# The second layer's first projection computed tile by tile, with its weights loaded earlier, and some expert weights loaded later

**Trace summary.** One profiled execution on the slowest core, in us unless ns is written; L12 is line 12 of the kernel. 1 busy time (PEld: TensorE's weight loads), 2 busy tenths in 40 slices (PEclk: granted clock), 3 DMA queues, 4 the chain that ended last, 5 costly groups with the idle time before them and its releaser, 6 DMA issues.

```text
span 1485.3 us, 17395 instructions
## 1 busy us (share of the span) xinstructions
PE 1244.1 (84%) x6662; PEld 725.0 (49%) x6662; DVE 696.0 (47%) x1544; ACT 330.4 (22%) x663; POOL 259.2 (17%) x265
## 2 busy tenths in 40 slices
PE   3899998988995979999884899888799868899881
PEld 1456475455554534656442465644555544455440
DVE  3326466455344454464334157453744434344325
ACT  4411125310333111111113201343013311111112
POOL 4210110001001224333230008100000012333320
PEclk9899999999996989999997899999999879999996
DMA  9757430045207889999996711202650389999985
GB/s 348 264 178 261 167 111 26 32 143 199 117 29 248 328 344 388 407 407 385 390 417 277 300 61 63 101 29 78 208 238 29 148 291 415 417 417 418 418 343 219
DMA packets 74677, 358.54 MB, mean 241 GB/s; under 512 B 13325, under 2 KB 22411, under 8 KB 39400
## 3 DMA queue, kind: packets, MB, share of 16 engines
q1 hardware_dynamic: 59164, 324.39, 56.6%
q0 software_dynamic: 12704, 22.03, 4.1%
q10 hardware_dynamic: 2732, 11.08, 1.9%
HBM read 340.36 MB, written 31.23 MB: 250 GB/s over the span
## 4 chain that ended last, share of the span: by engine, by line
PE 62%; DMA 17%; DVE 13%; issue 3%; ACT 3%; POOL 1%; SPq 1%; ACTq 0%; POOLq 0%; DVEq 0%
PE ps L1364 9%; PE ps L1418 8%; PE ps L1433 7%; PE ps L1204 5%; DMA work<-h_scratch,tabs 5%; DMA ring<-in_exp_up 4%; PE ps L1109 4%; DMA ring<-in_ada_w 3%; PE ps L1165 3%; PE ps L973 2%; PE ps L1136 2%; PE ps L1297 2%; DMA work<-y_scratch 2%; PE ps L1026 1%; PE ps L1211 1%
## 5 line engine op out<-in xcount | busy, mean ns | idle before, releaser
L1418 PE MATMUL ps<-ring,work 128*64 128x256 f32 x1312 | 152.6, 386 | 3.8 <-DMA ring<-in_exp_up 3.8
L1364 PE MATMUL ps<-ring,yT 128*128 128x512 f32 x320 | 141.0, 595 | 1.0 <-DVE yT L2156 1.0
L1418 PEld LDWEIGHTS ps<-ring,work 128*64 128x64 f32 x1312 | 97.8, 140 | 72.2 <-issue 31.2
L905 POOL DMA_INDIRECT y_scratch<-work,tabs x56 | 66.5, 1187 | 301.5 <-DVE work L2353 301.5
L900 POOL DMA_INDIRECT work<-h_scratch,tabs x60 | 62.3, 1038 | 291.5 <-DMA h_scratch<-work 265.8
L2033 DVE SCALAR_TENSOR_TENSOR work<-work,prmT 128x655 f32<-128x655 f32 x120 | 97.8, 895 | 0.0
L1364 PEld LDWEIGHTS ps<-ring,yT 128*128 128x128 f32 x320 | 59.5, 190 | 70.3 <-issue 68.4
L1204 PE MATMUL ps<-hT,ring 128*128 128x512 f32 x192 | 90.3, 614 | 1.1 <-DVE ring L2050 1.1
L1798 ACT ACTIVATE work<-ps 64x256 f32<-64x256 f32 x56 | 21.1, 376 | 285.8 <-PE ps L1418 285.7
L1418 PE MATMUL ps<-inv_s,work 128*64 128x256 f32 x304 | 72.3, 393 | 2.3 <-ACT work L1791 1.5
L1418 PE MATMUL ps<-mix_s,work 128*64 128x256 f32 x304 | 72.3, 393 | 0.0
(11 more groups left out here) (405 smaller groups left out, 2171.7 us busy)
## 6 DMA issues: line engine op xcount, KB each, us to landing
ring<-in_exp_gate SPq DMA_DIRECT2D x41, 1024.0 KB, 9.6
ring<-in_exp_up SPq DMA_DIRECT2D x41, 1024.0 KB, 12.5
ring<-in_ada_w SPq DMA_DIRECT2D x40, 1024.0 KB, 7.6
tables<-in_exp_down SPq DMA_DIRECT2D x25, 1024.0 KB, 11.4
ring<-in_exp_down SPq DMA_DIRECT2D x22, 1024.0 KB, 10.4
inv_s<-in_exp_gate SPq DMA_DIRECT2D x19, 1024.0 KB, 9.1
mix_s<-in_exp_up SPq DMA_DIRECT2D x19, 1024.0 KB, 12.1
ring<-in_w_in SPq DMA_DIRECT2D x16, 1024.0 KB, 8.5
```

The lines of the kernel that those rows point to most:

```text
L905: pool.indirect_dma_start(Y_half, bass.IndirectOffsetOnAxis(ap=rows.bitcast(U32), axis=0), ye[:, s, :], None, bounds_check=2 * T * TOPK - ...
L1364: last = mm(ps[:, (4, 6)[n % 2], :], yT[:, k, t * P:(t + 1) * P], wo[k // 2][:, k % 2, h * HALF:(h + 1) * HALF], start=(k == 0), stop=(k = ...
L1418: last = mm(ps[BR * q:BR * q + BR, 1, 0:FE], xe[:, s, kb, BR * h:BR * h + BR], w[q][:, k, :], start=(k == 0), stop=(k == KC - 1))
```

**Old kernel.**

| quantity | value |
|---|---|
| time, median of 3 runs | 1490.72 us (1487.97 to 1493.94) |
| profiled execution, its own time | 1487.11 us |
| profiled execution, span of its instructions | 1485.3 us |
| mean granted TensorE clock | 0.946 of full speed |
| TensorE matmul (PE) busy | 1244.1 us, 84% |
| VectorE (DVE) busy | 696.0 us, 47% |
| ScalarE (ACT) busy | 330.4 us, 22% |
| DMA | 358.54 MB, mean 241 GB/s |
| chain that ended last | PE 62%, DMA 17%, DVE 13% |

**Task.**

```python
def adaln(cvec, w, b):
    m = jax.nn.silu(cvec) @ w + b                      # w: 1024 x 6144 for each layer
    return [part[:, None, :] for part in jnp.split(m, N_MOD, axis=-1)]

def token_mixers(h, w_in, ...):
    u = h @ w_in
    ua, ub, uc, uq, uk, uv = jnp.split(u, np.cumsum(sizes)[:-1].tolist(), axis=-1)
    ya = conformer_conv(ua, dw_w, dw_b, ln_g, ln_b)    # ua: 512 columns; a * sigmoid(g), then 31 taps
    yb = hyena(ub, short_w, short_b, kf, hy_d)
    yc = fourier_mix(uc)
    ...
    yd = attend(q, k, v)
    y = jnp.concatenate([ya, yb, yc, yd], axis=-1) @ w_out

def trunk_layer(x, mods, n1, n2, mix_p, kf, attend, moe_p):
    sh1, sc1, g1, sh2, sc2, g2 = mods
    h = rmsnorm(x, n1) * (1 + sc1) + sh1
    y, k, v = token_mixers(h, *mix_p, kf, attend)
    x = x + g1 * y
    h = rmsnorm(x, n2) * (1 + sc2) + sh2
    x = x + g2 * hier_moe(h, *moe_p)
    return x, k, v
```

**Patch.** It has two parts.

At the change of layers, the weights of the convolution projection (two pieces of `w_in`) and modulation pieces 32 and 33 are issued directly behind the weights of the last overflow block, ahead of the reading back of `y_scratch`; the other modulation pieces and the loads behind them take other buffers and places. In the second layer the projection is computed for one token tile at a time (`conv_tile`): the tile's 32 products of 128 columns come right behind the transposes of the next tile, with one `ada` after each tile. `modulate` uses PSUM banks 6 and 7 for every tile, and VectorE and ScalarE take their steps for a tile one turn earlier. The first layer keeps its order.

At the start of the experts of each layer, the gate and up weights that go into `hT`'s storage (`gate_up_next(3 + l)`) are issued after GpSimd has issued the first two gathers (`set_up`), where before they were issued as soon as the last tile's router had read `hT`. The down weights of blocks 3 and 4 are issued earlier, without waiting for the gathers. TensorE computes the router of the last tile before the ranks of the tile ahead of it.

```diff
@@ sync
         def a_free(p):
             if p in (25, 41):
                 return p - 1
+            if p == 35:
+                return 34
@@
                 if j in (4, 5):
-                    sp.wait_ge(cv_mm, nth(l, cv_mm, 4))
+                    sp.wait_ge(cv_mm, nth(l, cv_mm, 5))
...
-                elif j in (2, 3):
-                    sp.wait_ge(a_used, 33 + j)
+                elif j == 3:
+                    sp.wait_ge(a_used, 40)
@@
-                in_unit(l, 2)
+                if l == 0:
+                    in_unit(l, 2)
                 in_unit(l, 3)
                 if l > 0:
-                    ada_piece(38)
-                    ada_piece(39)
                     table(mix_s, "mix_s", tab_in)
                     table(inv_s, "inv_s", tab_in)
@@
+                down_next(3)
                 gates_out(l, 1)
...
+                if l:
+                    down_next(4)
                 sp.wait_ge(hs_mm, nth(l, hs_mm, 10))
                 sp.wait_ge(ro_mm, nth(l, ro_mm, 5))
+                sp.wait_ge(set_up, 2 + KC + l + 1)
                 gate_up_next(3 + l)
-                for q in range(SLOTS):
-                    sp.wait_ge(xg_in[q], nth(l, xg_in[q], 16))
-                down_next(3)
-                if l:
-                    down_next(4)
@@
+                if l + 1 < DEPTH:
+                    sp.wait_ge(y_mm, nth(l, y_mm, NSTAT))
+                    in_unit(l + 1, 0)
+                    in_unit(l + 1, 1)
+                    ada_piece(32)
+                    sp.wait_ge(k_out, 16 * 2 * DEPTH)
+                    ada_piece(33)
@@
-                    if l + 1 < DEPTH and t:
-                        ada_piece(31 + t)
+                    if l + 1 < DEPTH and t < NT - 1:
+                        ada_piece(33 + t)
                 if l + 1 < DEPTH:
-                    in_unit(l + 1, 0)
-                    in_unit(l + 1, 1)
-                    ada_piece(36)
-                    ada_piece(37)
+                    in_unit(l + 1, 2)
+                    for p in range(37, 40):
+                        ada_piece(p)
@@ gpsimd
                 for n in range(SLOTS):
                     gather_rows(n, tabs[:, 0, n:n + 1], xg_in[n])
+                pool.sem_inc(set_up)
@@ tensor
+                def conv_tile(t):
+
+                    for n, m in enumerate((2, 0, 3, 1)):
+                        for k in range(KC):
+                            dst = ps[:, m, t * P:(t + 1) * P] if t < NT - 1 else ps[:, 4, m * P:(m + 1) * P]
+                            last = mm(dst, wc[k // 4][:, k % 4, m * P:(m + 1) * P], hT[:, k, t * P:(t + 1) * P],
+                                      start=(k == 0), stop=(k == KC - 1))
+                        if t == NT - 2 or t == NT - 1 and n == 3:
+                            last.then_inc(cv_mm, 1)
...
                 if l:
-                    pe.wait_ge(h_act, norm_event(l, 0, NT))
-                    pe.wait_ge(h_dve, norm_event(l, 0, NT))
+                    ada(32)
+                    ada(33)
+                    columns_of_x(l, 0, 0, (6, 7))
+                    ada(34)
+                    pe.wait_ge(w_full[0], w_count(l, CONV_U))
+                    pe.wait_ge(w_full[1], w_count(l, CONV_U + 1))
+                    for t in range(1, NT):
+                        tile_modulated(t - 1)
+                        columns_of_x(l, 0, t, (6, 7))
+                        conv_tile(t - 1)
+                        ada(34 + t)
+                    tile_modulated(NT - 1)
+                    conv_tile(NT - 1)
+                    ada(39)
@@
                 columns_of_x(l, 1, NT - 1, (4, 1))
+                router(NT - 1)
                 ranks(NT - 2)
-                router(NT - 1)
@@
-                    for t in range(NT):
-                        e = norm_event(l + 1, 0, t)
-                        if t >= 2:
-                            pe.wait_ge(h_act, e - 1)
-                            pe.wait_ge(h_dve, e - 1)
-                        columns_of_x(l + 1, 0, t, ((0, 1), (2, 3))[t % 2])
-                        for p in ((), (32,), (33, 34), (35,), (36, 37))[t]:
-                            ada(p)
@@ scalar
-                for t in range(NT + 2):
-                    if l + 1 < DEPTH and 1 <= t <= NT:
-                        scaled_rows(l + 1, 0, t - 1)
-                    if l + 1 < DEPTH and t >= 2:
-                        modulate(l + 1, 0, t - 2, (0, 2)[t % 2])
+                for t in range(NT + 1):
                     if t < NT:
                         act.wait_ge(x_new, nth(l, x_new, t + 1))
                         statistics(l + 1, 0, t, ycomb[t][:, 1, :])
+                    if l + 1 < DEPTH and t:
+                        modulate(l + 1, 0, t - 1, 6)
+                    if l + 1 < DEPTH and t < NT:
+                        scaled_rows(l + 1, 0, t)
@@ vector
-                    if l + 1 < DEPTH:
-                        if 1 <= t <= NT:
-                            root(l + 1, 0, t - 1).then_inc(st_dg, 1)
-                        if t >= 2:
-                            modulate(l + 1, 0, t - 2, (1, 3)[t % 2])
...
+                    if l + 1 < DEPTH and 1 <= t <= NT:
+                        modulate(l + 1, 0, t - 1, 7)
+                    if l + 1 < DEPTH and t < NT:
+                        root(l + 1, 0, t).then_inc(st_dg, 1)
```

More of the change, by code:

```diff
@@ L481, in trunk @@
             (st_sq, 10), (st_rt, 10), (st_dg, 10), (n_mm, 20), (h_act, 10), (h_dve, 10),
-            (cv_mm, 4), (cv_sig, 3), (cv_glu, 2), (cv_tap, 2 * TAPS),
+            (cv_mm, 5), (cv_sig, 3), (cv_glu, 2), (cv_tap, 2 * TAPS),
             (ln_mm, 1), (ln_ctr, 2), (ln_sq, 2), (ln_var, 1), (ln_rt, 2), (ln_out, 2), (ya_ok, 4),
@@ L535, in dn_count @@
             return earlier + 16 * uses(l, q, n + 1)
-        apos = [(4, 5, 0, 1, 2, 3)[p] if p < 6 else (4, 6)[p % 2] if 24 <= p < 32 or p >= 40 else 2 + p % 2 if p in (34, 35)
-                else 4 + p % 2 for p in range(24 * DEPTH)]
+        apos = [(4, 5, 0, 1, 2, 3)[p] if p < 6 else (4, 6)[p % 2] if 24 <= p < 32 or p >= 40
+                else (3, 9, 4, 5, 3, 4, 5, 3)[p - 32] if p >= 32 else 4 + p % 2 for p in range(24 * DEPTH)]
         def abuf(p, *dims):
-            return at(ring[:, apos[p], :] if apos[p] < 6 else mix_s.rearrange("p q t -> p (q t)"), 0, *dims)
+            return at(ring[:, apos[p], :] if apos[p] < 6 else hflat if apos[p] == 9 else mix_s.rearrange("p q t -> p (q t)"), 0, *dims)
         def a_sem(p):
@@ L546, in a_count @@
         def a_count(p):
-            if p >= 32 and apos[p] < 4:
+            if p >= 32 and apos[p] == 3:
                 return w_count(1, apos[p]) - 16 - 16 * apos[p:40].count(apos[p]) + 16
@@ L1093, in _, with tile_modulated @@
             for l in range(DEPTH):
-                if l:
-                    pe.wait_ge(h_act, norm_event(l, 0, NT))
-                    pe.wait_ge(h_dve, norm_event(l, 0, NT))
+                wc = [wbuf(CONV_U + h, 4, 512) for h in range(2)]
+                def conv_tile(t):
[6 more added lines that the diff above has]
+                            last.then_inc(cv_mm, 1)
+                def tile_modulated(t):
+                    pe.wait_ge(h_act, norm_event(l, 0, t + 1))
+                    pe.wait_ge(h_dve, norm_event(l, 0, t + 1))
+                if l:
+                    ada(32)
[12 more added lines that the diff above has]
+                    ada(39)
                 else:
                     pe.wait_ge(mods_ok, 3)
[L1099 to L1102, removed]
+                    pe.wait_ge(w_full[0], w_count(l, CONV_U))
+                    pe.wait_ge(w_full[1], w_count(l, CONV_U + 1))
+                for c in range(2 if l == 0 else 0):
                     for m in (2 + c, c):
                         for k in range(KC):
-                            if l == 0 and m == 2:
+                            if m == 2:
                                 pe.wait_ge(hm_act, k + 1)
@@ L1111, in _ @@
                             if k == KC - 1:
-                                last.then_inc(cv_mm, 1)
+                                last.then_inc(cv_mm, 1 + (m == 1))
                             place = 4 * (2 * c + (m < 2)) + k // 2
-                            if l == 0 and k % 2 and place == 0:
+                            if k % 2 and place == 0:
                                 filter_spectrum(0, 0, 1)
-                            elif l == 0 and k % 2 and place == 2:
+                            elif k % 2 and place == 2:
                                 filter_rest(0, 0)
-                            elif l == 0 and k % 2 and 0 <= place - 4 < NT:
+                            elif k % 2 and 0 <= place - 4 < NT:
                                 filter_rows(0, 1, place - 4)
-                            elif l == 0 and k % 2 and place in (10, 12):
+                            elif k % 2 and place in (10, 12):
                                 filter_spectrum(0, 1, place // 2 - 5)
-                            elif l == 0 and k % 2 and place == 14:
```

(14 more changed lines are left out.)

**After the run.** Faster: a run takes 1.3% less time than it did.

The changed kernel takes 1474.61 us (1468.89 to 1476.84), beside 1492.23 us for the kernel before in the same comparison: a ratio of 0.9871 with a 95% interval of 0.9851 to 0.9892, so 1.1 to 1.5% faster. What follows is therefore read stage by stage, each stage timed from an event just ahead of it.

What follows compares the result with a forecast made beforehand. The prediction took the change to act in two places on the path that sets the end, shifting everything behind: 12 us at the change of layers plus 5 and 3 at the expert starts make 20 us, so 1471 us, between 1463 and 1481.

Steps and rivals of the forecast that it cites:

- The forecast of this half: Change of layers: the projection starts about 809 us, not shortened, and ends near 856, about 12 us earlier.
- the allowance: Projection at the change of layers: 3 us added to 44 us until the granted clock rises from 0.52.
- The other half: Expert start: the gather starts near 469, gaining about 5 us in the first layer and 3 to 4 in the second.
- The way to the other side: Tile products keep half clock: 36 us more, projection ends 24 us later, kernel about 1507 us; chance of slower 0.04.

**Why the prediction was right in the sum, and wrong in one of its two terms.**

**The main cause.** The kernel became 1.3% faster because the second layer's convolution projection no longer waits for all five token tiles and six modulation pieces. Its first product stands 20.4 us behind the last expert scatter, where it stood 41.1 us behind it. The first tap of the convolution, which needs the whole projection, follows the scatter after 66.0 us instead of 80.5, so 14.5 us sooner (67.1 against 81.1 us on average over three traces with this half of the change as it is and two with the old one). With this half of the change alone the kernel took 0.9897 of the time before (0.9873 to 0.9921), 15 us less by the ratio and 13 by the medians. The early weights go through DMA engines that had little to do: from 780 to 788 us their busy share was 0.11 before, and with the change it was 1.05 from 782 to 790 us, so full.

**It takes both of its parts.** With the tile products put back behind all tiles, but the weights still loaded early, the first tap came 82.2 us behind the scatter. With the tile order kept, but the weights loaded behind the reads of the expert outputs, it came after 81.2 us. Both kernels, with the changed expert start in them, took 0.998 of the time before, no gain that can be measured. The order gives TensorE something to do while the later tiles are read, and only the early weights allow it to begin. Both kernels also keep the third part of this half, that VectorE and ScalarE take their steps for a tile one turn earlier; that part does not bring the gain by itself, but whether the gain needs it was not tried.

**The forecast of this half held: 12 us by forecast, 14.5 in the traces.** It said that the work is not shortened but begins about 809 us and ends near 856. It began at 811.01 and the products ended at 854.00. Of the 2 us by which it began late, 1.6 us lie ahead of the stage: the last scatter was issued at 790.62, and at 788.99 before. Counted from the scatter the products began after 20.4 us, where the forecast comes to 20.0, although the scatter took 3.95 us to land and not 2.11, with loads that were moved ahead still in flight beside it (3.27 to 4.00 us in the four traces with the early loads, 2.11 or 2.12 in the three without). The duration was 43.0 us, where the forecast had 44 and added 3 for a slow clock: the last of the five modulation pieces, 1.04 us, came behind the products, and the 3 us were not needed. The first tile's 64 instructions took 7.15 us, since the granted clock had risen from 0.50, the lower of its two levels, to 1.00 at about 808 us, while TensorE worked from 804.72 to 808.3. In the four other kernels with tile products it still stood at 0.50 when they began, and the first tile took 7.61 to 9.05 us, so the allowance was not groundless, only too large. Counted from the scatter the projection ended 15.9 us sooner than before.

**What the start gains is not all kept.** The first product came 20.7 us sooner, but 4.8 us of it go back into a longer projection (43.0 us against 38.2), as transposes and modulation pieces that ran ahead of it now run within it. Another 1.4 us go into the way to the first tap, where the last modulation piece and its row on ScalarE now stand last; the forecast had nothing for that. That is why the kernel with the weights loaded behind the reads gains nothing though its first product still comes some 7 us sooner than before: its projection took 44.8 us.

**The other half, forecast at 8 us, gave 4 to 8 us by its own timing and about 4 in the traces.** The forecast had the gather held up until 474 by a store of 8.98 us, with two loads of 1 MB beside it, and let it start near 469 once they were out of the way. It did: the store took 3.7 us and the gather started at 470.48, released by its index table; counted from the end of the mixers the gathers of the two layers started 4.9 and 4.3 us sooner, where 5 and 3 to 4 were forecast. The step that failed is that the gather would stay as short as it was. The same two loads now run beside the gather, and it takes 6.56 and 6.82 us in the two layers, where it took 2.75 and 3.43. The wait was moved from the store to the gather and not removed. With the expert start alone changed the kernel took 0.9961 of the time before (0.9946 to 0.9976). From the end of the mixers to the first scatter the four traces with this expert start needed 42.2 us in the first layer and 43.6 in the second on average, the two traces with the old one 45.4 and 44.1.

That the sum came out is in part luck. The first half gave 2.5 us more than its 12 and the second about 4 less than its 8, so some 18 us by the stages, and 17.6 by the medians, stand beside the 20 of the forecast.

That the gather is slow because of the loads was shown by issuing them when both gathers have landed: the gather took 2.95 and 5.15 us, those stretches 39.3 and 40.5 us, and the kernel 1469.68 us beside 1493.74, a ratio of 0.9835 (0.9799 to 0.9870). Against the old expert start that is 6.1 and 3.6 us, so the 8 us of the forecast were there to be had by this one trace, but not with the loads issued where the change issues them.

The Trainium skill, DMA: Bandwidth & Descriptors, section "Issuing engines are not separate DMA queues", says that transfers started by different engines run on the same 16 DMA engines and interleave. By that rule a gather that GpSimd starts shares the engines with loads that SyncE starts, and the traces agree: in the first layer it took 6.56 us with the loads, 2.75 and 2.95 without.

**The way to the other side did not come.** It had the tile products at half the clock for their whole length, 36 us more. At a granted clock of 1.00 nothing of that is to be seen (where the clock was still at 0.50 it cost 0.5 to 1.9 us, in the first tile alone); the products of 128 columns went at 7.15 us for 64 instructions, as the trace of the kernel before showed for the same shape.

**What to carry to other kernels.**

Where an engine idles while its inputs come tile by tile, work that needs one tile at a time can be put between the tiles, but the order pays only if the weights are already there: look for idle DMA time ahead of the stage, and test the order and the loads apart. When a load delays a short transfer on the critical path, moving it behind that transfer can hand the delay to the next one, as here from the store to the gather; let it wait for the landing, if its own use is far enough off. And one pair of traces can be off by some 2 us for a stage (the same expert start took 41.5 to 43.6 us in four traces): compare the stage in all traces that share it.

**What the runs showed of the hardware.**

The increment that stands behind both gathers in GpSimd's program released the loads before the second gather began: in the changed kernel the loads were issued at 470.88 and 471.25, and the second gather's instruction ran from 471.90; in the second layer they were issued at 1184.33, with the second gather at 1185.31. The chain of waits shows two entries of GpSimd's sequencer for the line of the gathers before that, read here as one for each gather:

```profile
469.65 0.05 POOLq L906
...
470.25 0.03 POOLq L906
```

So an increment of the sequencer behind an indirect transfer did not mark that the transfer had been handed over. A wait on the transfer's own landing did.

With the store of the last rows, 512 KB, the same was seen the other way: 8.98, 8.45, 9.02 and 8.05 us beside the two loads, and 2.6 to 5.1 us in the two layers of the five kernels that issue these loads later (3.7 in the first layer of the changed kernel).
